# Narrow expert blocks multiply in fp32 on both column halves of the array, from the raw weights

## The chip, the cores and the metric

One core of one Trainium2 chip runs the kernel. The metric is the device time of one execution in microseconds (us). Of the kernel before there are three timed executions and one more that was profiled; all durations and start times below come from the profiled one.

## What is computed

The kernel is one decoder layer over 512 tokens of width 1024. It has a token-mixing part (attention and a spatial gate, some 440 us of the span), and then a mixture of experts, which is what the change touches:

```
logits = xt @ w_router + b_router            # 512 tokens, 32 experts
top_val, top_idx = lax.top_k(logits, 4)      # each token goes to 4 experts
hid = clamped_swiglu(xb @ w_gate_up[e] + b_gate_up[e])   # 1024 -> 2048 -> 1024
y   = hid @ w_down[e] + b_down[e]                        # 1024 -> 1024
out = segment_sum(y * row_w)                 # added back to the tokens
```

All weights are float32: 8 MB of `w_gate_up` and 4 MB of `w_down` for each expert. The gate is in the even columns of the 2048, the up part in the odd ones.

## The kernel before

**Blocks and pieces.** The 512 x 4 assignments are cut into blocks, each with one expert and either up to 128 tokens (wide) or up to 64 (narrow). `wide(b)` says which: blocks 0 to 2 and the even ones below 29 are wide, all others narrow. With these inputs there are 34 blocks, 18 of them narrow. A block's weights come in 12 pieces of 1 MB: pieces 0 to 7 are gate-up (128 rows of the contraction, 2048 columns), pieces 8 to 11 are down (two times 128 rows of the contraction, 1024 columns each).

**Steps.** The work is in steps, written out by hand for each engine (`block_step` of every engine). Step s does the gate-up product of block s (`step.now` says if it is wide) and the down product of block s-1 (`step.before`). Steps 3, 5, ... 29 have a narrow gate-up and a wide down product, steps 4, 6, ... 28 the reverse, and steps 30 to 33 are narrow in both. A last down product of block 33 follows. Steps 5 to 28 are a loop of 12 pairs.

**The way of a weight piece.** SyncE (SP) issues its transfer into one of 6 buffers `raw_b` (L473). ScalarE (ACT) copies it to `whi`, a rounded float32r (L884), VectorE (DVE) makes the rest `wlo = raw - whi` (L1324), and then the raw buffer is free and `low_made` lets SP issue the piece six further on (`wait_raw_free`). There are 4 pairs of `whi` and `wlo`. TensorE (PE) multiplies the float32r parts. For a wide block `three` (L1415 to L1417) makes hi x hi, hi x lo and lo x hi: 3 matmuls for each 512 columns. For a narrow block the stationary operand holds the high part of the 64 tokens in columns 0 to 63 and their low part in columns 64 to 127, so two matmuls (L1638, L1639) do it, and the sums of the tokens stand in two halves of the partitions of PSUM.

**Whole pieces.** Some pieces (`WHOLE`) are not split: PE multiplies them in fp32 straight from the raw buffer (`whole_gate_up` L1698, `whole_down` L1708), and the buffer is free when PE has used it. In steps with narrow gate-up and wide down these are pieces 2, 5 and 10, in the reverse steps piece 10, in the all-narrow steps 4, 6, 9 and 11. With 64 tokens such a matmul fills 64 of the array's 128 columns. Each fp32 matmul leaves two records in the trace, each with its own weight load.

**After the products.** For a narrow block ACT copies the upper half of the partitions (`fold`, L842; L863 and L952 for the down product) and DVE adds the lower half (L1289, L1314). DVE clamps, ACT makes the gate, DVE makes `hid` (L1307), PE turns `hid` and the gathered tokens with 8 transposes each (L1608). ACT makes their high part and, where needed, a plain copy for the whole pieces (`x_whole`, `h_whole`), DVE the low part. Biases are a matmul with a selecting stationary operand (L1645, L1658), 4 for gate-up and 2 for down. GpSimd (POOL) gathers the tokens of later blocks and scatters the results with an accumulating transfer into `acc_dram` (L593). ACT and DVE work up to two or three pieces ahead of PE, in an order written out by hand.

**Two places in the mixing part** are used below as well: `weigh` (L1510) multiplies in fp32 into one half of the partitions, and the loop at L1540 multiplies in fp32 into the lower and the upper half by turns.

Of the kernel before, what the change touches and what calls it, by code (L numbers as in the profile page):

```python
# [6 lines left out]
F32 = mybir.dt.float32  # L7
# [4 lines left out]
ALU = mybir.AluOpType  # L12
# [36 lines left out]
WHOLE = {(True, False): (10,), (False, True): (2, 5, 10), (False, False): (4, 6, 9, 11)}  # L49
# [4 lines left out]
def build(nc, x, mix_norm_g, w_in, w_attn_out, sgu_ln_g, sgu_ln_b, w_spatial, b_spatial, w_sgu_out, w_mix_out,  # L54
          ffn_norm_g, w_router, b_router, w_gate_up, b_gate_up, w_down, b_down, final_norm_g, out):
    ctx = ExitStack()
    with ctx:
# [142 lines left out]
        biasr = at(A0 + 119 * K, [2 * E, 3 * D], F32, "biasr")  # L200
        selh = at(A0 + 56 * K, [2 * E, P], F32R, "selh")
        seld = at(A0 + 56 * K + 512, [2 * E, P], F32R, "seld")
        nselh = at(A0 + 58 * K, [2 * E, P], F32R, "nselh")
        nseld = at(A0 + 58 * K + 512, [2 * E, P], F32R, "nseld")
        selt = at(A0 + 57 * K, [2 * E, BLOCKS], F32, "selt")
# [11 lines left out]
        bias = at(B0 + 36 * K, [2 * E, 3 * D], F32R, "bias")  # L217
        gu = at(B0 + 20 * K, [HALF, 2 * D], F32, "gu")
        part = at(A0 + 120 * K, [HALF, 2 * D], F32, "part")
        x_whole = at(A0 + 128 * K, [P, 2 * P], F32, "x_whole")  # L220
        h_whole = at(A0 + 129 * K, [P, 2 * P], F32, "h_whole")
# [49 lines left out]
        xt_made, ht_made = sem("xt_made"), sem("ht_made")  # L271
        gu_read, part_made, y_part_made = sem("gu_read"), sem("part_made"), sem("y_part_made")
# [37 lines left out]

        M0 = N_MIX
# [22 lines left out]
        gu_all = ps[:, 0:4, :].rearrange("p b c -> p (b c)")  # L334
        gu_two = gu[:].rearrange("p (c two) -> p two c", two=2)
# [5 lines left out]
        def whole(step):  # L341

            return WHOLE.get((step.now, step.before), ())

        def whole_x(step):

            return [j for j in whole(step) if j < GU_P]

        def whole_h(step):

            return [j - GU_P for j in whole(step) if j >= GU_P]

        def evenly(ks):

            return slice(ks[0], ks[-1] + 1, ks[1] - ks[0] if len(ks) > 1 else 1)

        def split_pieces(step):

            return [j for j in range(PER_E) if j not in whole(step)]

        def static_step(s):

            done = sum(PER_E - len(WHOLE.get((wide(b), wide(b - 1)), ())) for b in range(1, s))
            return Step(s, wide(s), wide(s - 1), wide(s - 2) if s >= 2 else None, wide(s + 1), done, done % SPLIT_B)
# [21 lines left out]
        def prior(step):  # L386
# [3 lines left out]
            return [j - PER_E for j in range(PER_E) if j not in WHOLE.get((step.before, step.past), ())]  # L390
# [1398 lines left out]
```

## Time and profile before

| | |
|---|---|
| median of 3 executions | 1650.13 us (1649.09 to 1652.57) |
| the profiled execution | 1651.59 us, span 1649.8 us |
| PE busy | 1565.9 us, 95% of the span |
| DVE busy | 1178.4 us, 71% |
| ACT busy | 967.5 us, 59% |
| weights and all else read from HBM | 478.57 MB |
| granted PE clock, mean | 0.983 of full speed |

The span is what the profiler sees from the first to the last instruction; 1.8 us of the execution lie outside it. The expert part runs from about 440 us to about 1626 us. "Busy" is the time in which at least one instruction of the engine was under way; for PE it includes instructions that overlap in the pipeline. The DMA share is the mean busy share of the core's 16 DMA engines.

### The profile page before, as it was taken

What the parts mean: (1) busy time and instruction counts of PE and PEld (TensorE: products, weight loads), DVE (VectorE), ACT (ScalarE), POOL (GpSimd) and SP (SyncE); (2) the same over time, 40 slices, a digit from 0 to 9 for tenths busy, and PEclk for the clock granted to TensorE, in tenths of its full rate; (3) what the DMA queues carried; (4) which work ended last, traced back from release to release, by engine and by line L of the source; (5) the groups of instructions that cost most, each with busy time, mean ns of one, the idle gap of its engine ahead of it and who ended that gap; (6) DMA issues with size and microseconds to landing.
All of it is one profiled execution on the core that took longest, in us unless ns stands there. A gap on an engine that the chain in (4) does not pass through costs nothing.

```text
span 1649.8 us, 19939 instructions
## 1 busy us (share of the span) xinstructions
PE 1565.9 (95%) x6831; PEld 1114.4 (68%) x6831; DVE 1178.4 (71%) x895; ACT 967.5 (59%) x824; POOL 213.0 (13%) x251
## 2 busy tenths in 40 slices
PE   6999999995899999999999999999999999999994
PEld 5997777894676766667676676666667676655443
DVE  3215555647787888887788887888887888866775
ACT  5234445235566666766667676666766677655553
POOL 1000000101111111211112112121111112111111
PEclk9999999997999999999999999999999999999996
DMA  7232123355699999999999999999999899899882
GB/s 236 78 102 77 51 73 112 106 205 217 243 346 357 381 367 368 379 367 393 354 366 382 367 385 360 371 371 364 372 368 387 346 363 375 360 361 349 345 332 105
DMA packets 99500, 488.36 MB, mean 296 GB/s; under 512 B 13286, under 2 KB 37350, under 8 KB 47168
## 3 DMA queue, kind: packets, MB, share of 16 engines
q1 hardware_dynamic: 90192, 464.84, 72.1%
q0 software_dynamic: 9264, 22.93, 5.3%
q8 instruction: 28, 0.46, 0.1%
q14 instruction: 16, 0.13, 0.0%
HBM read 478.57 MB, written 19.14 MB: 302 GB/s over the span
## 4 chain that ended last, share of the span: by engine, by line
PE 81%; DVE 8%; issue 5%; ACT 4%; DMA 2%; ACTq 0%; SPq 0%; DVEq 0%; POOLq 0%
PE ps L1415 13%; PE ps L1417 12%; PE ps L1416 12%; PE ps L1638 9%; PE ps L1639 8%; PE ps L1698 8%; PE ps L1708 6%; PE ps L1608 3%; DVE wlo L1324 3%; ACT whi L884 2%; PE ps L1645 2%; DVE hid L1307 1%; PE ps L1490 1%; PE ps L1510 1%; PE ps L1658 1%
## 5 line engine op out<-in xcount | busy, mean ns | idle before, releaser
L1324 DVE TENSOR_TENSOR wlo<-raw,whi 128x2048 fp32r<-128x2048 f32 x329 | 744.5, 2284 | 173.5 <-ACT whi L884 173.0
L884 ACT ACTIVATE whi<-raw 128x2048 fp32r<-128x2048 f32 x329 | 617.5, 1911 | 104.8 <-DMA raw<-in_w_gate_up 36.5
L1415 PE MATMUL ps<-whi,xth 128*128 128x512 f32 x512 | 206.8, 404 | 19.0 <-DVE xtl L1268 10.7
L1417 PE MATMUL ps<-whi,xtl 128*128 128x512 f32 x512 | 202.0, 395 | 0.0
L1416 PE MATMUL ps<-wlo,xth 128*128 128x512 f32 x512 | 201.8, 394 | 0.0
L1638 PE MATMUL ps<-whi,xth 128*128 128x512 f32 x432 | 177.0, 410 | 11.7 <-DVE wlo L1324 11.5
L1639 PE MATMUL ps<-wlo,xth 128*128 128x512 f32 x432 | 169.4, 392 | 0.0
L1415 PEld LDWEIGHTS ps<-whi,xth 128*128 128x128 f32 x512 | 97.6, 191 | 52.9 <-issue 16.6
L1698 PE MATMUL ps<-raw,x_whole 128*64 128x512 f32 x288 | 131.3, 598 | 0.0
L1708 PE MATMUL ps<-raw,h_whole 128*64 128x512 f32 (+1 forms) x280 | 126.9, 596 | 0.0
L974 DVE TENSOR_TENSOR wlo<-raw,whi 128x2048 fp32r<-128x2048 f32 x26 | 59.6, 2292 | 93.3 <-ACT whi L683 93.3
L1638 PEld LDWEIGHTS ps<-whi,xth 128*128 128x128 f32 x432 | 81.2, 188 | 66.3 <-issue 35.4
L1417 PEld LDWEIGHTS ps<-whi,xtl 128*128 128x128 f32 x512 | 97.4, 190 | 21.2
L1416 PEld LDWEIGHTS ps<-wlo,xth 128*128 128x128 f32 x512 | 97.5, 191 | 18.6
L590 POOL COPY cur_y<-xidx 64x1 int32 (+3 forms) x33 | 41.6, 1259 | 456.6 <-DVE yb L1314 264.2
L1415 PE MATMUL ps<-xnh,whi 128*128 128x512 f32 x224 | 89.5, 400 | 3.6 <-DVE xnl L990 3.6
L1639 PEld LDWEIGHTS ps<-wlo,xth 128*128 128x128 f32 x432 | 81.2, 188 | 15.1
L1638 PE MATMUL ps<-whi,hth 128*128 128x512 f32 x204 | 84.7, 415 | 5.3 <-DVE hth L1280 5.3
L1417 PE MATMUL ps<-xnh,wlo 128*128 128x512 f32 x224 | 88.0, 393 | 0.0
L1416 PE MATMUL ps<-xnl,whi 128*128 128x512 f32 x224 | 88.0, 393 | 0.0
L1698 PEld LDWEIGHTS ps<-raw,x_whole 128*64 128x64 f32 x288 | 36.5, 136 | 74.8 <-issue 74.6
L1708 PEld LDWEIGHTS ps<-raw,h_whole 128*64 128x64 f32 (+1 forms) x280 | 42.4, 157 | 65.5 <-issue 64.4
(318 smaller groups left out, 2465.6 us busy)
## 6 DMA issues: line engine op xcount, KB each, us to landing
raw<-in_w_gate_up SPq DMA_DIRECT2D x272, 1024.0 KB, 8.1
raw<-in_w_down SPq DMA_DIRECT2D x136, 1024.0 KB, 7.6
raw<-in_w_in SPq DMA_DIRECT2D x18, 1024.0 KB, 5.0
raw<-in_w_mix_out SPq DMA_DIRECT2D x4, 1024.0 KB, 4.8
x_in<-in_x SPq DMA_DIRECT2D x4, 512.0 KB, 5.5
raw<-in_w_attn_out SPq DMA_DIRECT2D x2, 1024.0 KB, 5.1
raw<-in_w_sgu_out SPq DMA_DIRECT2D x2, 1024.0 KB, 5.0
h<-in_x SPq DMA_DIRECT2D x1, 2048.0 KB, 9.0
```

Of the source, the lines that this page charges most:

```text
L590: nc.gpsimd.tensor_copy(cur_y[0:rows], xidx[0:rows, bass.ds(b, 1)]).then_inc(idx_copied, 1)
L884: nc.scalar.activation(whi_b[split_slot(step, j)][:], raw_b[j % RAW_B][:], ACT.Copy).then_inc(high_made, 1)
L974: nc.vector.tensor_tensor(wlo[n % SPLIT_A][:], raw[n % RAW_A][:], whi[n % SPLIT_A][:].bitcast(F32), ALU.subtract).then_inc(low_made, 1)
L1324: nc.vector.tensor_tensor(wlo_b[split_slot(step, j)][:], raw_b[j % RAW_B][:], whi_b[split_slot(step, j)][:].bitcast(F32), ALU.subtract).th ...
L1415: nc.tensor.matmul(out_ap, sta[0], mov[0], start=first, stop=False)
L1416: nc.tensor.matmul(out_ap, sta[0], mov[1], start=False, stop=False)
L1417: return nc.tensor.matmul(out_ap, sta[1], mov[0], start=False, stop=last)
L1608: return nc.tensor.transpose(t_ps[:, k * w:(k + 1) * w], src[0:w, cols], ident[0:w, 0:w])
L1638: nc.tensor.matmul(out_ap, hi, mov[0], start=first, stop=False)
L1639: return nc.tensor.matmul(out_ap, hi, mov[1], start=False, stop=False)
L1698: ins = nc.tensor.matmul(ps[0:w, q, :], x_whole[:, at_ * w:(at_ + 1) * w], raw_b[j % RAW_B][:, q * 512:(q + 1) * 512], start=False, stop=F ...
L1708: ins = nc.tensor.matmul(ps[0:w, 6 + q, :], h_whole[:, (2 * at_ + two) * w:(2 * at_ + two + 1) * w], raw_b[j % RAW_B][:, two * D + q * 512 ...
```

## The change

A narrow block no longer uses split weights at all. All its 12 pieces are multiplied in fp32 from the raw buffer, and both column halves of the array are used: the lower half of the stationary columns (partitions 0 to 63 of PSUM) makes the first half of the output columns, the upper half makes the second. Of each piece, first both products of one half are issued and then both of the other:

```
-WHOLE = {(True, False): (10,), (False, True): (2, 5, 10), (False, False): (4, 6, 9, 11)}
+PACKED = {(True, False): range(GU_P, PER_E), (False, True): range(GU_P), (False, False): range(PER_E)}

+            def packed_gate_up(step, j):
+                wait_landed(pe, step.s, j)
+                for half in range(2):
+                    for q in range(2):
+                        cols = slice((2 * half + q) * 512, (2 * half + q + 1) * 512)
+                        ins = nc.tensor.matmul(ps[half * HALF:(half + 1) * HALF, q, :], x_nar[:, j, :], raw_b[j % RAW_B][:, cols],
+                                               start=(j == 0), stop=False)
+                ins.then_inc(piece_used, 1)

+            def packed_down(s, i, slot):
+                wait_landed(pe, s, slot)
+                for half in range(2):
+                    for two in range(2):
+                        k = 2 * i + two
+                        cols = slice(two * D + half * 512, two * D + (half + 1) * 512)
+                        ins = nc.tensor.matmul(ps[half * HALF:(half + 1) * HALF, 6, :], h_nar[:, k % 4, k // 4, :],
+                                               raw_b[slot % RAW_B][:, cols], start=(k == 0), stop=False)
+                ins.then_inc(piece_used, 1)
```

The wide blocks have no whole piece any more: piece 10 of the steps with a wide down product is split like the others. The operands of the narrow blocks are plain fp32 copies, made by ACT in two parts:

```
+                    for ready, k in ((xth_made, 0), (xtl_made, KD // 2)):
+                        nc.scalar.activation(x_nar[:, k:k + KD // 2, :], ..., ACT.Copy).then_inc(ready, 1)
...
+                    for ready, k in ((hth_made, 0), (htl_made, 2)):
+                        nc.scalar.activation(h_nar[:, k:k + 2, :, :], ..., ACT.Copy).then_inc(ready, 1)
```

The gate-up sums of a narrow block now lie on all 128 partitions (512 gate and 512 up columns), so the fold, the additions of DVE and `part` are gone; DVE clamps 128x512 twice out of PSUM, the gate and `hid` are 128x512, and `turn_hidden` is 4 transposes of 128x128 in place of 8 of 64 rows. The down result is copied by two activations of ACT, without DVE:

```
+            def narrow_rows(dst, signal):
+                nc.scalar.activation(dst[0:HALF, 0:512], ps[0:HALF, 6, :], ACT.Copy, scale=cur_w[0:HALF, 0:1])
+                nc.scalar.activation(dst[0:HALF, 512:D], ps[HALF:P, 6, :], ACT.Copy, scale=cur_w[HALF:P, 0:1]).then_inc(signal, 1)
```

The biases of a narrow block take 2 matmuls for gate-up and 1 for down; for that the bias table gets a second copy on partitions 64 to 127 (four more transfers by POOL, two more copies of ACT, two more subtractions of DVE, once), and the selecting tiles reach over 128 partitions. The written order of ACT and DVE is new:

```
+                highs(step, (3, 4, 5, 6))
+                hidden_high(s - 1, step.before)
+                highs(step, (7, 8, 9, 10))
+                tokens_high(s + 1, step.after)
+                highs(step, (11,))
+                gated(s, step.now)
+                highs(following(step), (0, 1, 2))
+                rows(s - 1, step.before, weights)
```

`highs` leaves packed pieces out. DVE has the same order with `lows`, `hidden_low` and `tokens_low` (both only for wide blocks), then both clamps, piece 11 and `hidden`. The order of PE, SP and POOL is that of before; a raw buffer of a packed piece is free when PE has used it.

## Rows read from the trace of the kernel before

**Rows 1.** The page's first part: busy time of each engine.
```profile
PE 1565.9 (95%) x6831; PEld 1114.4 (68%) x6831; DVE 1178.4 (71%) x895; ACT 967.5 (59%) x824; POOL 213.0 (13%) x251
```

**Rows 2.** Windows: length, busy time and records of each engine, clock, DMA share, GB/s.
```profile
715.00:725.00 10.00, 10.00 (x36) 5.54 (x35) 10.00 (x6) 7.30 (x7) 0.00 (x0) 1.00 0.63 252
725.00:785.00 60.00, 59.06 (x246) 41.48 (x245) 47.40 (x27) 39.46 (x29) 11.45 (x12) 1.00 1.01 392
1520.70:1557.50 36.80, 33.92 (x119) 18.14 (x119) 25.06 (x15) 21.34 (x18) 5.87 (x6) 1.00 0.89 345
```

**Rows 3.** Chain that ended last, 700 to 850: start, length, what.
```profile
699.58 0.43 PE ps L1415
...
716.16 3.58 PE ps L1708 x8
...
770.15 0.43 PE ps L1415
```

**Rows 4.** Waits of SP's queue, 500 to 1600: us, times, longest.
```profile
SPq L473 <- DVE wlo L1324: 340.3, 172, 4.4
SPq L473 <- PE ps L1708: 295.8, 33, 9.9
SPq L473 <- PE ps L1698: 201.0, 35, 7.1
```

**Rows 5.** Timeline of PE over one pair: start, length, line, shapes, records, idle before.
```profile
712.23 0.50 PE L1638 MATMUL ps<-whi,hth 128*128 128x512 f32 x1
...
722.36 0.50 PE L1638 MATMUL ps<-whi,xth 128*128 128x512 f32 x1
...
742.08 1.20 PE L1645 MATMUL ps<-bias,nselh 64*128 64x512 f32 x4
743.21 1.09 PE L1608 MATMUL ps<-ident,xgat 128*128 128x128 f32 x8
744.06 0.48 PE L1415 MATMUL ps<-whi,hth 128*128 128x512 f32 x1
...
755.87 0.73 PE L1658 MATMUL ps<-bias,seld 64*128 64x512 f32 x2
757.23 0.49 PE L1415 MATMUL ps<-whi,xth 128*128 128x512 f32 x1 [0.64 <-DVE xtl L1268]
...
768.98 1.17 PE L1608 MATMUL ps<-ident,hid 64*128 64x64 f32 x8
```

**Rows 6.** Timeline of PE, single records at the change from L1510 to L1540.
```profile
266.89 0.38 PE L1510 MATMUL ps<-probT,v 128*64 128x256 f32 x1
266.90 0.32 PE L1540 MATMUL ps<-wspT,vv 128*64 128x128 f32 x1
267.11 0.38 PE L1510 MATMUL ps<-probT,v 128*64 128x256 f32 x1
267.33 0.32 PE L1540 MATMUL ps<-wspT,vv 128*64 128x128 f32 x1
267.43 0.27 PE L1510 MATMUL ps<-probT,v 128*64 128x128 f32 x1
```

**Rows 7.** Line 1540: records, duration in ns (min/median/max), first and last start.
```profile
L1540 PE MATMUL ps<-wspT,vv x64: 272/273/324, 266.9 to 270.9; 128*64 128x128 f32 x64
```

**Rows 8.** SP's transfers at line 473: us from issue to landing.
```profile
DMA to landing us min/median/max: 4.6/8.0/13.7
```

**Rows 9.** Timeline of SP in the narrow steps.
```profile
1520.70 16.37 SPq L473 DMA_DIRECT2D raw<-in_w_gate_up  x8
...
1557.51 16.39 SPq L473 DMA_DIRECT2D raw<-in_w_gate_up  x8
```

**Rows 10.** Timeline of PE and ACT, last down product and what follows.
```profile
1609.54 1.05 PE L1608 MATMUL ps<-ident,hid 64*128 64x64 f32 x8
1625.46 0.73 PE L1658 MATMUL ps<-bias,nseld 64*128 64x512 f32 x2
...
1628.86 1.06 ACT L954 ACTIVATE yh<-gu 64x1024 fp32r<-64x1024 f32 x1 [1.46 <-DVE gu L1314]
```

More of the change, by code:

```diff
@@ L389, in prior @@
                 return [j - PER_E for j in range(PER_E)]
-            return [j - PER_E for j in range(PER_E) if j not in WHOLE.get((step.before, step.past), ())]
+            return [j - PER_E for j in range(PER_E) if j not in PACKED.get((step.before, step.past), ())]
         def split_slot(step, j):
@@ L407, in wait_raw_free @@
         def wait_raw_free(eng, step, j):
-            if j in whole(step) or j < 0 and j not in prior(step):
+            if j in packed(step) or j < 0 and j not in prior(step):
                 eng.wait_ge(piece_used, stream(step.s, j) + 1)
@@ L877, in loop_high @@
             def loop_high(step, j):
-                if j in whole(step):
+                if j in packed(step):
                     return
@@ L910, in block_step @@
             def block_step(step, weights):
                 s = step.s
-                for j in range(PER_E):
-                    ahead(step, j + 2)
-                    if j == 4:
-                        if whole_h(step):
-                            whole_hidden(s - 1, step.before, whole_h(step))
-                        hidden_high(s - 1, step.before)
-                    if j == 8:
-                        if not step.now:
-                            fold(s, step.past)
-                        if whole_x(following(step)):
-                            whole_tokens(s + 1, step.after, whole_x(following(step)))
-                        tokens_high(s + 1, step.after)
-                    if j == (10 if step.now else 11):
-                        gated(s, step.now)
@@ L927, in block_step @@
-                rows(s - 1, step.before, weights, step.now)
+                highs(step, (3, 4, 5, 6))
[6 more added lines that the diff above has]
+                rows(s - 1, step.before, weights)
             def set_by(b):
@@ L1334, in _, with lows @@
[L1334 to L1360 removed]
+            def lows(step, js):
+                for j in js:
+                    if j not in packed(step):
+                        dve.wait_ge(high_made, split_count(step, j))
+                        nc.vector.tensor_tensor(wlo_b[split_slot(step, j)][:], raw_b[j % RAW_B][:],
+                                                whi_b[split_slot(step, j)][:].bitcast(F32), ALU.subtract).then_inc(low_made, 1)
@@ new lines, in _, with block_step @@
+            lows(static_step(1), (0, 1))
+            gate_up(0, True)
+            tokens_low(1)
+            hidden(0, True)
+            lows(static_step(1), (2,))
+            def block_step(step):
+                s = step.s
+                lows(step, (3, 4, 5, 6))
+                if step.before:
+                    hidden_low(s - 1)
+                lows(step, (7, 8, 9, 10))
+                if step.after:
+                    tokens_low(s + 1)
+                gate_up(s, step.now)
+                lows(step, (11,))
+                hidden(s, step.now)
+                lows(following(step), (0, 1, 2))
```

328 lines of the change are left out of this document (104 added, 224 removed).

## The prediction
> **What bounds the kernel now.** Read the busy shares first: PE 95%, DVE 71%, ACT 59% [rows 1]. Then take one pair of steps out of the loop. In the chain of waits the same place in two successive pairs (the first product after the narrow block's hidden values are turned) stands at 699.58 and 770.15, so a pair lasts 70.6 us [rows 3]. The timeline of PE shows the products of that pair back to back, with one wait worth naming, 0.64 us before the wide gate-up [rows 5]. So PE sets the pace of the pair. But the transfers are close behind. The windows show the DMA engines at share 1.01 and 392 GB/s for 60 us and at 0.63 for 10 us [rows 2]: per pair they are idle for 10 x 0.37 = 3.7 us and busy for about 67 us. In that idle time SP stands at full raw buffers; its longest waits, 9.9 us, are for the whole down pieces [rows 4]. In the all-narrow steps (36.8 us each [rows 9]) PE is busy 33.9 us and the DMA share is 0.89, that is 32.8 us [rows 2]. The question is thus twofold: how fast does PE become, and how much of that lies above the floor that the transfers set.
>
> **PE with the two halves.** An fp32 matmul of 512 columns is two records. Eight of them, one whole piece, take 3.58 us on one half of the array [rows 3], so a record takes 0.44 us (one unit). A packed piece is 8 records too, in the order A A A A B B B B (A and B are the halves). Three prices are possible. If the halves never overlap, the piece takes 8 units, 3.5 us. If a record can start only after every record issued before it has started, only the last record of one half overlaps with the first of the other: starts at units 0, 1, 2, 3, 3, 4, 5, 6 and the next piece's first at 6, so 6 units, 2.6 us. If each half has a queue of its own, the halves run side by side: 4 units, 1.8 us.
>
> Rows of the mixing part decide between these. At 266.89 us the upper half works through products of L1510. Three more records wait behind that one, and its starts go on at 267.11 and 267.43. Yet the first product of L1540, issued after all of these and meant for the lower half, starts at 266.90 [rows 6]. It overtook three older records of the other half. The next one for the lower half starts at 267.33, just when only three records (one of L1510, two of L1540) were left waiting behind the one running in the upper half. This looks like three records waiting per half beside the one that runs, and a group of four is exactly what the changed order hands to each half: the four of A go in, the four of B go in beside them, and A's next four enter as its own move up. The throughput agrees: from 267.33 on, some 60 records of 128 columns start within 3.6 us, 0.06 us each [rows 6, 7], while one half alone needs 0.22 us for 256 columns, or 0.11 for 128 [rows 6]. I take 4 units, 7.2 us for four pieces with a changeover of 0.1 at either end; the ends 1.8 and 3.5 us per piece I keep for the rivals.
>
> The Trainium skill says otherwise (TensorE: Matmul & The Clock Gate, Part 3: Packing small matmuls, The mechanism): matmuls are "pc-monotone in start AND end", with no reordering; by that rule a piece would be 2.6 us. The start at 266.90 ahead of 267.11 and 267.43 does not agree with it, so I follow the row and keep the rule as a rival.
>
> **The pair on PE, part by part** [rows 5]:
> - Narrow gate-up, 8 pieces (two of them whole): 742.08 - 722.36 = 19.7, less 0.85 for eight transposes (744.06 - 743.21), is 18.9 us. After: 2 x 7.2 = 14.4. -4.5.
> - Narrow down with its bias: 722.36 - 712.23 = 10.1. After: 7.2 and one bias record of about 0.4, 7.6. -2.5.
> - Wide down: 755.87 - 744.06 = 11.8, of which 3.6 for the whole piece, so a split one costs 2.74. After, four split: 11.0. -0.8.
> - Narrow gate-up bias: 1.13, halved: -0.5. Narrow `turn_hidden`: 770.15 - 768.98 = 1.17 [rows 3] to about 0.45: -0.6 (with the changeover). The wait of 0.64 goes, as DVE now makes the token's low part before the clamps and no fold stands ahead: -0.6.
> Sum: -9.5, so PE would need 61 us for the pair. The splits removed (8 of 20 per pair) take load off ACT and DVE, which were no bound.
>
> **What is late next: the transfers.** The bytes of a pair are unchanged, so the 67 us of busy DMA remain, and PE at 61 falls below them. PE will now stand and wait for raw weights in the narrow stretches. A second loop is almost as long. The narrow pieces hold their raw buffers until PE has used them. In a step with wide gate-up the buffers of pieces 8 to 11 come free only when PE is past the wide product. Follow it once around: piece 8 of the narrow gate-up step lands; copy and subtraction, 4.2 us; PE does four wide down pieces (11.0), eight wide gate-up pieces (22), turns and biases (2.5), and the first packed down piece (1.8), with some 2 us of waits for the split pieces at its start: 39. Then the freed buffer's transfer, at best 4.6 us and 5.5 as it will have company [rows 8], and six more transfers at 67 / 24 = 2.8, 17. Sum 66. Two loops of 67 and 66 that share the same buffers will rarely both run without a gap; I add 1.2 us and take 68.2 us for a pair, -2.4. The bounds: 66 if the transfers speed up a little with less traffic of ACT and DVE (the same 1 MB pieces show both 4.6 and 13.7 us [rows 8]), and 70.6 if the gaps eat it all.
>
> Steps 3 to 29 are 13.5 pairs: -2.4 x 13.5 = -32.
> Steps 30 to 33: PE needs 12 x 1.8 + about 2.5 = 24, the transfers 32.8; with a gap, 33.8 instead of 36.8. -3.0 x 4 = -12.
> The end: from the turn of the last hidden values to the last bias 1625.46 + 0.73 - 1609.54 = 16.7 us [rows 10], two of the four pieces being split late. After: ACT first copies the y of block 32 (1.3), the turn (0.5), two copies of `h_nar` (0.9), 7.2 of PE, 0.4 of bias: 10.3, or about 11 by the last transfers. -5.5. Behind it ACT, DVE and ACT took 1628.86 - 1626.2 = 2.7 us to the start of `yh`; two copies of 64x512 by ACT alone take about 1.4. -1.2.
> The start: four more small transfers, two more copies on ACT and two more subtractions on DVE for the biases. They lie beside PE's last mixing products; if that cover is thin they cost 3 us, if it holds nothing. I take +1.
> Wide steps 1 and 2 don't change. POOL's part is the same but for broader selecting tiles, issued 10 us and more ahead of their use: 0.
>
> Sum: -32 - 12 - 5.5 - 1.2 + 1 = about -50. Against the profiled execution 1651.6 (span 1649.8 and 1.8 around it) that is 1602. The median of the runs shown is 1.5 us lower: **1601 us**.
>
> **Rivals.**
> *Only the seams overlap* (6 units; 15%). Every start waits for all earlier starts, as the quoted rule has it. Four pieces are 25 units, 11.0 us. Pair: gate-up +3.1, down with bias +1.3, the rest -2.5 as above: +1.9, x 13.5 = +26; PE is the bound and the transfers are covered. Narrow steps: 22 + 11 + 2.2 = 35.2, -6. End: -3 and -1, start +1. Sum +17: 1667, slower. It decides as soon as a packed piece costs more than about 2.4 us, where the pair reaches 70.6 again. For it: the order AAAABBBB has only two changes of half per piece, and L1540 alternates after two records, so a queue just one record shorter than I read would show first here. Against: the overtaking record.
> *No overlap* (8 units; 4%). Four pieces 14.1 us: pair +11, x 13.5 = +150, narrow steps +7.5 each, +30, end nothing: about 1830. Against it speaks the 0.06 us of L1540.
> *The gain is lost in the buffers* (15%). PE is fast, but SP finds its buffers taken in the wide stretch and empty in the narrow one, and the pair stays at 70. Then only the narrow steps, the end and a fifth of the pairs' gain are left: -12 - 7 + 1 - 8 = -26, 1625. For it: the two loops above are equally long, and a landing takes 8.0 us in the median [rows 8], not 5.5. Against: before, SP's idle time was all waiting for PE and DVE [rows 4], and PE now frees the buffers of pieces in half the time.
> *The transfers themselves get faster* (8%): pairs at 66, narrow steps at 32.5: -62 - 17 - 6 = 1565.
>
> **Numbers.** The forecast (pairs from 67 to 69.5) has 58%, its own range is 1585 to 1618. Faster by over 0.2% (what a measurement of this kernel can tell from no change): 58 + 15 + 8 = 81%, less 1 for a buffer case that ends at nothing: 80%. Within 0.2%: 3%. Slower: 17%, nearly all of it the seams case (a price between 1.8 and 2.6 falls between these). The range leaves out the two slow rivals' ends and part of the fast one: 1573 to 1643.
>
> **What would show it.** In the profile after: packed records in groups of four pieces within 7.2 us when nothing waits, and starts of one half's records inside the other half's group (4 units), or 11.0 (6 units), or 14 (8). The DMA share of the loop near 1.0 and a pair of 67 to 69.5 us; PE's busy share falls, and idle time with a DMA as releaser appears ahead of narrow gate-up products. DVE down to about half the span. SP's waits for PE's packed down pieces shorter than 9.9 us. If PE stays without a gap while the pair is 72 or more, the halves don't overlap as read; if the DMA share stays at 0.95 with PE waiting, it is the buffers. A granted clock that falls to 1.2 GHz in the narrow stretches, where PE now stands idle between pieces, would double a piece to 3.5 us and push the pair above my range.

## The result: 1561 us, 5.4% faster, and where the time went

The kernel after takes 1561.09 us (median of four runs, 1559.64 to 1564.34), the kernel before beside it 1651.35. The ratio is 0.9457, with a 95% interval from 0.9436 to 0.9477. That is 40 us less than the forecast and below the whole range. The profiled execution of after took 1559.64, its span 1557.9.

First the page of after: busy time of each engine, two lines of the group list (line, engine, operation, shapes, count | busy us, mean ns | idle before and its releaser), and SP's two transfer lines (count, KB each, median us to landing).

```profile
PE 1427.3 (92%) x6761; PEld 967.5 (62%) x6761; DVE 767.5 (49%) x679; ACT 658.5 (42%) x668; POOL 206.5 (13%) x255
...
L1268 DVE TENSOR_TENSOR wlo<-raw,whi 128x2048 fp32r<-128x2048 f32 x184 | 417.4, 2295 | 154.4 <-ACT whi L876 153.6
...
L1570 PE MATMUL ps<-raw,x_nar 128*64 128x512 f32 x1152 | 266.1, 600 | 22.5 <-DMA raw<-in_w_gate_up 22.2
...
raw<-in_w_gate_up SPq DMA_DIRECT2D x272, 1024.0 KB, 10.5
raw<-in_w_down SPq DMA_DIRECT2D x136, 1024.0 KB, 12.1
```

Against [rows 1] DVE fell from 1178 to 768 us and ACT from 968 to 659: each narrow split piece has lost its copy and its subtraction. PE still shows 92%, but 1152 packed records hold it for 266.1 us, 0.23 us each, where one half's record took 0.44 [rows 3]. And now a DMA releases it.

A good ruler for all kernels of this study is POOL's gather of the token rows (`xgat`), once per step, where a step's gate-up ends. Of after, the timeline of POOL (start, length, what) at steps 2, 28, 29, 30, 31 and 32:

```profile
498.81 1.06 POOL L572 DMA_INDIRECT xgat<-hn_dram,cur_x  x1 [0.81 <-POOL cur_x L569]
...
1367.70 1.07 POOL L572 DMA_INDIRECT xgat<-hn_dram,cur_x  x1 [0.80 <-POOL cur_x L569]
1392.09 1.00 POOL L572 DMA_INDIRECT xgat<-hn_dram,cur_x  x1 [0.80 <-POOL cur_x L569]
1426.20 1.00 POOL L572 DMA_INDIRECT xgat<-hn_dram,cur_x  x1 [0.79 <-POOL cur_x L569]
1458.20 1.00 POOL L572 DMA_INDIRECT xgat<-hn_dram,cur_x  x1 [0.79 <-POOL cur_x L569]
1488.57 1.00 POOL L572 DMA_INDIRECT xgat<-hn_dram,cur_x  x1 [0.79 <-POOL cur_x L569]
```

The same gathers of before start at 500.10, 1419.14, 1450.44 and so on. Thirteen pairs lie between those of steps 2 and 28. The table has every stretch (us), and what the prediction made of it:

| stretch | before | after | difference | predicted |
|---|---|---|---|---|
| up to step 2's gather | 500.1 | 498.8 | -1.3 | +1 |
| 13 pairs | 919.0 (70.7 each) | 868.9 (66.8 each) | -50.2 | -31 |
| step 29 | 31.3 | 24.4 | -6.9 | -1.2 |
| steps 30 to 33 | 148.6 (36.8 in the loop) | 126.4 (34.1, 32.0, 30.4, 29.9) | -22.2 | -12 |
| end | 50.8 | 39.4 | -11.3 | -6.7 |
| sum | 1649.8 | 1557.9 | -91.9 | -50 |

One pair of after on PE answers to [rows 5] (timeline: start, length, line, shapes, records, idle before and its releaser):

```profile
700.03 0.65 PE L1529 MATMUL ps<-ident,xgat 64*128 64x64 f32 x8
700.61 7.14 PE L1596 MATMUL ps<-raw,h_nar 128*64 128x512 f32 x32
707.67 0.49 PE L1578 MATMUL ps<-bias,nseld 128*128 128x512 f32 x1
708.10 7.14 PE L1570 MATMUL ps<-raw,x_nar 128*64 128x512 f32 x32
715.17 1.22 PE L1529 MATMUL ps<-ident,hid 128*128 128x128 f32 x8
716.32 3.70 PE L1570 MATMUL ps<-raw,x_nar 128*64 128x512 f32 x16
720.47 1.94 PE L1570 MATMUL ps<-raw,x_nar 128*64 128x512 f32 x8 [0.45 <-DMA raw<-in_w_gate_up]
...
729.80 0.80 PE L1336 MATMUL ps<-whi,hth 128*128 128x512 f32 x1 [3.36 <-DVE wlo L1268]
...
767.84 0.65 PE L1529 MATMUL ps<-ident,xgat 64*128 64x64 f32 x8
```

A group of 32 packed records, four pieces, takes 707.67 - 700.61 = 7.06 us: four units of 0.44 us for each piece. Where PE has caught up with the transfers it takes a piece as it lands (1.94 us, after a wait of about 0.5 for the DMA). The one long wait, 3.36 us, is for the first split piece of the wide down, and PE starts the wide down slowly behind it.

Windows of after (length, busy time and records of PE, PEld, DVE, ACT, POOL, granted clock, DMA share, GB/s): the pairs, two of the last narrow steps, and two stretches behind that wait.

```profile
514.00:1360.00 846.00, 789.95 (x3516) 510.51 (x3513) 448.78 (x257) 389.99 (x331) 148.55 (x150) 0.97 0.99 393
1426.00:1488.50 62.50, 51.32 (x226) 15.48 (x224) 3.96 (x6) 7.38 (x19) 6.81 (x12) 1.00 1.01 415
730.00:732.00 2.00, 2.00 (x5) 1.61 (x6) 2.00 (x1) 1.52 (x1) 0.62 (x1) 0.50 0.96 401
736.00:738.00 2.00, 2.00 (x10) 1.62 (x10) 2.00 (x3) 1.51 (x2) 0.00 (x0) 1.00 0.95 371
```

SP's waits between 500 and 1500 us, where [rows 4] showed before (what it waited for: us in total, times, longest):

```profile
SPq L459 <- DVE wlo L1268: 360.5, 158, 4.3
SPq L459 <- PE ps L1570: 208.3, 129, 8.4
SPq L459 <- PE ps L1596: 185.2, 64, 9.1
```

The narrow steps now move 415 GB/s where they moved 345 [rows 2]. The window of the pairs, 514 to 1360 us, showed 369 GB/s before and 393 after. At 730 the granted clock stands at 0.50 (1.2 GHz), at 736 at 1.00 (2.4 GHz) again: 5 records in 2 us against 10.

### The profile page after: what moved, and what is told of

The parts are those of the page before. It is cut to its first block, busy times and chain, and to the rows that moved or that the text cites. A ratio compares the mean times of both kernels' runs of the same rounds, so it can differ in the third digit from the quotient of the medians.

```text
span 1557.9 us, 18896 instructions
## 1 busy us (share of the span) xinstructions
PE 1427.3 (92%) x6761; PEld 967.5 (62%) x6761; DVE 767.5 (49%) x679; ACT 658.5 (42%) x668; POOL 206.5 (13%) x255
## 3 DMA queue, kind: packets, MB, share of 16 engines
q0 software_dynamic: 9424, 23.33, 5.8%
## 4 chain that ended last, share of the span: by engine, by line
PE 73%; DMA 17%; DVE 6%; ACT 3%; issue 1%; SPq 0%; ACTq 0%; DVEq 0%; POOLq 0%
PE ps L1336 18%; PE ps L1337 17%; PE ps L1338 17%; DMA raw<-in_w_down 14%; PE ps L1596 7%; PE ps L1570 7%; DMA raw<-in_w_gate_up 3%; DVE wlo L1268 2%; ACT whi L876 2%; PE ps L1529 1%; PE ps L1411 1%; PE ps L1431 1%; PE ps L1556 1%; PE ps L1578 1%; DMA raw<-in_w_in 1%
## 5 line engine op out<-in xcount | busy, mean ns | idle before, releaser
L1268 DVE TENSOR_TENSOR wlo<-raw,whi 128x2048 fp32r<-128x2048 f32 x184 | 417.4, 2295 | 154.4 <-ACT whi L876 153.6
L876 ACT ACTIVATE whi<-raw 128x2048 fp32r<-128x2048 f32 x184 | 350.4, 1914 | 173.9 <-DMA raw<-in_w_down 123.7
L1570 PE MATMUL ps<-raw,x_nar 128*64 128x512 f32 x1152 | 266.1, 600 | 22.5 <-DMA raw<-in_w_gate_up 22.2
L1336 PE MATMUL ps<-whi,xth 128*128 128x512 f32 x512 | 205.0, 400 | 6.4 <-DVE wlo L1079 3.3
L1337 PE MATMUL ps<-wlo,xth 128*128 128x512 f32 x512 | 201.6, 394 | 0.0
L1570 PEld LDWEIGHTS ps<-raw,x_nar 128*64 128x64 f32 x1152 | 86.4, 136 | 177.6 <-issue 110.6
L1596 PE MATMUL ps<-raw,h_nar 128*64 128x512 f32 x576 | 130.4, 598 | 7.2 <-DMA raw<-in_w_down 5.3
L1337 PEld LDWEIGHTS ps<-wlo,xth 128*128 128x128 f32 x512 | 97.5, 190 | 19.5
L1337 PE MATMUL ps<-wlo,hth 128*128 128x512 f32 x256 | 107.4, 420 | 0.0
L1338 PE MATMUL ps<-whi,htl 128*128 128x512 f32 x256 | 106.6, 417 | 0.0
L942 DVE TENSOR_TENSOR wlo<-raw,whi 128x2048 fp32r<-128x2048 f32 x26 | 59.6, 2292 | 93.4 <-ACT whi L671 93.4
## 6 DMA issues: line engine op xcount, KB each, us to landing
raw<-in_w_gate_up SPq DMA_DIRECT2D x272, 1024.0 KB, 10.5
```

Of the source, the lines that this page charges most:

```text
L876: nc.scalar.activation(whi_b[split_slot(step, j)][:], raw_b[j % RAW_B][:], ACT.Copy).then_inc(high_made, 1)
L942: nc.vector.tensor_tensor(wlo[n % SPLIT_A][:], raw[n % RAW_A][:], whi[n % SPLIT_A][:].bitcast(F32), ALU.subtract).then_inc(low_made, 1)
L1268: nc.vector.tensor_tensor(wlo_b[split_slot(step, j)][:], raw_b[j % RAW_B][:], whi_b[split_slot(step, j)][:].bitcast(F32), ALU.subtract).th ...
L1336: nc.tensor.matmul(out_ap, sta[0], mov[0], start=first, stop=False)
L1337: nc.tensor.matmul(out_ap, sta[0], mov[1], start=False, stop=False)
L1338: return nc.tensor.matmul(out_ap, sta[1], mov[0], start=False, stop=last)
```

## The experiments

Two questions were open. Do the halves run side by side for the reason that the prediction gave? And where do the 40 us come from that it did not see: do the transfers run faster when ACT and DVE read less, or had the removed splits held the kernel before?

**1. Undo the expensive part of the work, keep the splits (light_before).** In the kernel before, the narrow split pieces lose their `wlo` product and keep copy and subtraction, so the output lacks the low part of those weights:

```diff
-    nc.tensor.matmul(out_ap, hi, mov[0], start=first, stop=False)
-    return nc.tensor.matmul(out_ap, hi, mov[1], start=False, stop=False)
+    return nc.tensor.matmul(out_ap, hi, mov[0], start=first, stop=False)
```

> The kernel before, with the product with wlo of every narrow split piece left out (half of its narrow split products), everything else in place, all splits of ACT and DVE too. PE's work in a pair falls by about 9 x 0.9 = 8 us to some 62 us, as in the changed kernel. Theory 1 (the floor of the transfers was lower than I read it: a DMA share of 0.89 also counts transfers that start and end alone; saturated they move 422 GB/s): pair 66.5 to 68 us, all-narrow steps 31 to 33 us, total about 1585 to 1600. Theory 2 (the copies of ACT and subtractions of DVE slow the transfers, and only the changed kernel is rid of them): the DMA rate stays near 392 GB/s or below wherever ACT and DVE work, pair 68 to 70 us, narrow steps 33 to 35 us, total 1610 to 1625.

Measured: 1616.51 us, ratio 0.9786 (0.9764 to 0.9808). The gathers of steps 2 and 28 start at 498.10 and 1397.38, a pair of 69.2 us; steps 31 to 33 take 34.5, 36.0 and 35.1. So with TensorE relieved, something near 69 us takes over that the kernel after doesn't have. PE's relief alone brings 34 of the 90 us. These are about the numbers of theory 2, but its reason, slower transfers, is refuted by the next experiment; experiment 9 shows another.

**2. Put traffic back into the kernel after (extra_traffic).** Eight more ACT copies and eight more DVE additions of 128x2048 in each step of the last loop, on buffers that nothing uses there (VectorE's loop below is run twice in a step, and ScalarE has one like it):

```diff
+    for i in range(4):
+        nc.vector.tensor_tensor(wlo_b[i % 3][:], wlo_b[3][:].bitcast(F32), wlo_b[3][:].bitcast(F32), ALU.add).then_inc(extra_dve, 1)
...
```

> The changed kernel, with 8 more copies of ACT (128x2048, some 1.9 us each) and 8 more additions of DVE (128x2048, 2.3 us each) in each of the three all-narrow steps of the last loop, on tiles that nobody uses there. Theory 1 (saturated transfers don't mind): narrow steps stay at 30 to 32 us, DMA rate 415 to 422 GB/s, total +0 to +3 us against the changed kernel's 1561. Theory 2: the rate falls to about 385 GB/s while they run, each of the three steps +2 to +3 us, total +6 to +9 us.

Measured: 1564.36 us, ratio 0.9477 (0.9462 to 0.9493), an interval that overlaps the one of after. Steps 31 to 33, which hold the additions, take 31.99, 30.35 and 29.89 us against 32.00, 30.37 and 29.88. The window of steps 31 and 32:

```profile
1424.80:1487.00 62.20, 50.93 (x225) 15.54 (x222) 22.47 (x15) 29.93 (x31) 11.96 (x12) 1.00 1.02 417
```

DVE went from 4 to 22 us and ACT from 7 to 30, and the DMA engines still moved 417 GB/s. The reads of ACT and DVE didn't slow the transfers here: the mechanism of the rival "the transfers themselves get faster" falls, although its 1565 us was the nearest number.

**3. Sixteen records for one half in a row (runs4).** The narrow gate-up takes four pieces at a time, first all 16 records of the lower half, then 16 of the upper:

```diff
-    wait_landed(pe, step.s, j)
+    RUN = 4
+    if j % RUN:
+        return
+    for i in range(j, j + RUN):
+        wait_landed(pe, step.s, i)
     for half in range(2):
+        for i in range(j, j + RUN):
...
```

> The changed kernel, but in the narrow gate-up product the order is: of four pieces all products of the lower half (16 records), then all of the upper half (16 records). Queue theory with three records waiting per half beside the running one: the upper half can start when the lower one has four left, so a group of four pieces lasts 12 + 16 = 28 units of 0.44 us, 12.3 us. If a half's queue is unlimited: 16 units, 7.1 us. If only the seams overlap: 31 units, 13.6 us. In the changed kernel the group takes 7.1 us. The total rises where PE becomes the bound again: by queue theory some 40 to 80 us.

Measured, in a single execution: 1793.03 us, a pair of 80.0 us (gathers 496.97 and 1537.46), narrow steps of 41 to 44. Its timeline of PE for one group of 32 records, whole, up to 1638.0, and from 1638.0:

```profile
1631.43 13.66 PE L1575 MATMUL ps<-raw,x_nar 128*64 128x512 f32 x32 [4.92 <-DMA raw<-in_w_gate_up]
...
1631.43 6.74 PE L1575 MATMUL ps<-raw,x_nar 128*64 128x512 f32 x12 [4.92 <-DMA raw<-in_w_gate_up]
...
1638.00 1.08 PE L1575 MATMUL ps<-raw,x_nar 128*64 128x512 f32 x4
```

Twelve records start one by one until 1637.57. From 1638.00 starts come in twos (1638.00 and .01, 1638.43 and .49, 1638.86 and .92, 1639.29 and .35), four times, then one by one again. The records don't name their half, but where one half works alone a record starts every 0.43 us, never two at a time, so the second of the twos is the 17th record. The upper half thus starts when exactly three records are left waiting behind the one that runs in the lower half, and four records of each half overlap. It is the three that were read from [rows 6].

The 13.66 us must not be read by themselves: 31 units, the price if only the seams overlap, would be 13.6 too. The first four records start 0.85 to 0.91 us apart, at a granted clock of 0.50 (1631 to 1633 us) and 0.69 (to 1635), which adds 1.4 us; the rest are 28 units, as the twos say.

That the three places belong to each half by itself is not shown. One room of three for both halves together gives the same 28 units here, the same 20 for eight in a row and the same full overlap for four and two in a row.

The total missed its expectation: it rose by 232 us, not by 40 to 80. The longer groups explain some 5 us each, two in a pair and two in a narrow step; PE also has to wait until all four pieces have landed, 4.92 us before the group shown.

**4. Eight in a row (runs2).** The same edit with `RUN = 2`.

> The kernel after, with two pieces (8 records) of one column half ahead of 8 of the other in the narrow gate-up group. Each half takes its own line of waiting records; the run with 16 in a row showed that the other half starts when three of them are left waiting behind the one that runs. Theory Q (three may wait per half): of each 8 records of one half the first 4 run alone (4 units of 0.43 us), the last 4 beside records of the other half, so a group of 32 records, standing in memory, takes about 8 + 8 + 8 + 8 less 4 at each of three seams = 20 units, 8.6 us, in place of 7.1. Rival U (waiting room has no such small limit, and 16 in a row was slow for another reason): 7.1 us. Rival N (overlap only at a seam's one record): 29 units, 12.5 us. The pair of steps: 67.5 to 69 us by Q, 66.8 by U, 72 or more by N.

Measured, in a single execution: 1559.51 us. Of PE, the group and what precedes the wide down:

```profile
708.89 8.97 PE L1575 MATMUL ps<-raw,x_nar 128*64 128x512 f32 x32
...
739.82 0.50 PE L1336 MATMUL ps<-whi,hth 128*128 128x512 f32 x1 [1.04 <-DVE wlo L1268]
```

The group took 20 units as the theory of three waiting records says (8.6 us and the tail of the last record). But the pair did not become longer: 66.5 us (499.13 to 1363.87). PE's two us per four pieces went into time in which it had waited; the wait of 3.36 us is gone, and with it the low clock. Two groups in a pair make 4 us that PE had to spare in the kernel after. The expectation was right for the group and wrong for the pair.

**5. Halves by turns (alternate).** Each piece's matmuls go A, B, A, B, so its records go A A B B A A B B, in gate-up and down alike:

```diff
-    for half in range(2):
-        for q in range(2):
+    for q in range(2):
+        for half in range(2):
...
```

> The changed kernel with the halves by turns (A A B B A A B B in records) in place of A A A A B B B B. By the queue theory both orders keep both halves full: groups of four pieces 7.0 to 7.1 us, total the same within 3 us. If the changed order lost overlap at its seams, this one would be faster by more than that.

Measured: 1560.73 us, ratio 0.9452 (0.9436 to 0.9467), a pair of 67.0. The same as after within the intervals, and a group of 32 takes 7.09 us: runs of four fit in the waiting room and cost nothing against runs of two.

**6. Only one half (one_half).** The same packed products, all written to the lower half of the array:

```diff
-    ins = nc.tensor.matmul(ps[half * HALF:(half + 1) * HALF, q, :], x_nar[:, j, :], raw_b[j % RAW_B][:, cols],
+    ins = nc.tensor.matmul(ps[0:HALF, 2 * half + q, :], x_nar[:, j, :], raw_b[j % RAW_B][:, cols],
...
```

The columns that belong to the upper half are missing from the result.

> The changed kernel, but both halves' products of every narrow piece are written to partitions 0 to 63 (other banks), so only the lower column half works; number, size and order of the matmuls are the same, and the upper partitions of the narrow blocks hold nothing useful. If the gain comes from the halves running side by side, a group of four pieces takes 32 units, 14.0 us, in place of 7.1; PE is the bound of every pair (61 + 21 = 82 us) and of the narrow steps (about 45 us): total 1561 + 13.5 x 15 + 4 x 13.5 + 7 = about 1825 us. If it came mainly from the missing splits, the total would stay below 1650.

Measured, in a single execution: 1812.17 us, a pair of 80.2, narrow steps of 41 to 44, and 13.95 us for a group of 32 records (from 750.59 us). Without the second half fp32 from the raw weights is 10% slower than before, so the change pays only with both halves at work.

**7. The floor of the transfers (light_after).** The kernel after with the high-by-high product alone in the wide pieces, so that PE is no bound; the wide blocks' low parts are missing:

```diff
-    ins = three(ps[:, q, :], (xth[:, j, :], xtl[:, j, :]), (whi_b[s][:, cols], wlo_b[s][:, cols]), j == 0, False)
+    ins = nc.tensor.matmul(ps[:, q, :], xth[:, j, :], whi_b[s][:, cols], start=(j == 0), stop=False)
...
```

> The changed kernel with two of the three products of every wide split piece left out: PE's work in a pair falls from 61 to about 39 us, all copies and subtractions remain. It shows the transfers' own floor. My step took 67 us of busy DMA per pair: then the pair stays at 66.8 us. If the floor is 26.3 MB at 422 GB/s, 62.4 us, plus 2 us for scatters, the pair falls to 63 to 65 us and the total by 25 to 50 us. All-narrow steps stay at 30 to 31.6 us.

Measured, in a single execution: 1535.84 us, a pair of 65.0 (492.30 to 1337.33), steps 31 to 33 of 31.4, 30.8 and 30.3. Windows of the pairs:

```profile
514.00:1337.00 823.00, 625.54 (x2264) 301.45 (x2263) 447.89 (x258) 388.23 (x333) 158.25 (x152) 0.83 1.00 401
```

With PE busy three quarters of the time and a DMA share of 1.00 the pair stays at 65.0 us: that is the transfers' floor with this traffic, not 67.

**8. Fewer scattered rows (scatter2).** `scatter` writes 2 rows instead of a block's full count, so most of the blocks' results don't arrive:

```diff
-    scatter(b, copies, rows)
+    scatter(b, copies, 2)
```

> The changed kernel, but each scatter of a block's result moves 2 rows of it in place of 64 or 128 (the other rows are not added). It tests why a pair's transfers run at 393 to 401 GB/s and those of the narrow steps at 415. If the scatters (wide ones above all) cost the rest: dips of the rate after L581 vanish, the rate in the pairs rises to 410 or more, a pair falls by 1 to 2.3 us, total -15 to -30 us. If ACT's and DVE's traffic costs it: rate and pair as in the changed kernel, total -3 to 0 us.

Measured: 1539.78 us, ratio 0.9318 (0.9303 to 0.9334), a pair of 65.5. The software queue moved 15.23 MB in place of 23.33. At the 423 GB/s of an undisturbed window of this run (below) those 8.1 MB are 19 us, and 21 were gained. So the scatter costs about its bytes, on a path that the transfers now fill. The rate over the pairs did not rise to the 410 GB/s that were expected; it stayed at 393 (514 to 1350 us), with fewer bytes in less time. In the second window DVE and ACT are busy nearly throughout, and the rate stays:

```profile
700.00:715.00 15.00, 15.00 (x72) 6.16 (x69) 1.22 (x1) 2.39 (x3) 1.87 (x3) 1.00 1.02 423
...
730.00:745.00 15.00, 15.00 (x66) 11.91 (x65) 14.53 (x8) 12.74 (x9) 5.31 (x3) 1.00 1.01 422
```

**9. Splits without their length (light_before_short).** The kernel of experiment 1, with the subtraction of the narrow split pieces cut to 128 of 2048 columns; their `wlo` was in no product there:

```diff
-    nc.vector.tensor_tensor(wlo_b[split_slot(step, j)][:], raw_b[j % RAW_B][:], ...
+    w = PIECE if (step.now if j < GU_P else step.before) else 128
+    nc.vector.tensor_tensor(wlo_b[split_slot(step, j)][:, 0:w], raw_b[j % RAW_B][:, 0:w], ...
```

> The lighter kernel of before (no wlo product of the narrow split pieces), and in those pieces the subtraction that makes wlo covers 128 columns in place of 2048; wlo there is not used in a product, so nothing else of the values moves. It tests what holds that kernel at 69.2 us per pair of steps and about 35 us per narrow step, where the kernel after needs 66.8 and about 31. Theory S (VectorE's subtractions, some 2.3 us for each split piece, free the raw buffers late and so hold back the transfers): the pair falls to 67 to 68 us, the narrow steps to 32 to 33, the run to about 1585 to 1595 us. Rival C (ScalarE's copies and the order in which pieces are fed hold it): the pair stays at 69, the narrow steps at 34 to 36, the run within 5 us of 1616.

Measured: 1559.81 us, ratio 0.9434 (0.9417 to 0.9452). The pair is 66.3 us (501.19 to 1363.52), steps 31 to 33 take 34.8, 30.2 and 29.0. It is the time of the kernel after, with the written order and ACT's copies of before in place. So shorter subtractions on VectorE are enough for what the change gained beyond PE's relief, and they bring more than either theory expected.

The trace shows how they held the kernel. First light_before (timeline of DVE, then two windows), then the same two views of light_before_short at the same place:

```profile
710.67 2.29 DVE L1324 TENSOR_TENSOR wlo<-raw,whi 128x2048 fp32r<-128x2048 f32 x1 [1.11 <-ACT whi L884]
712.88 1.22 DVE L1287 TENSOR_SCALAR gm<-ps 128x1024 f32<-128x1024 f32 x1
714.02 2.28 DVE L1324 TENSOR_TENSOR wlo<-raw,whi 128x2048 fp32r<-128x2048 f32 x1
716.22 1.22 DVE L1293 TENSOR_SCALAR um<-ps 128x1024 f32<-128x1024 f32 x1
```

```profile
710.00:715.00 5.00, 5.00 (x14) 1.97 (x14) 4.33 (x3) 3.30 (x3) 0.32 (x1) 1.00 0.70 249
...
725.00:730.00 5.00, 5.00 (x22) 2.94 (x21) 4.05 (x3) 2.45 (x4) 4.17 (x2) 1.00 0.65 208
```

```profile
705.07 0.29 DVE L1325 TENSOR_TENSOR wlo<-raw,whi 128x128 fp32r<-128x128 f32 x1 [1.11 <-ACT whi L884]
705.28 1.22 DVE L1287 TENSOR_SCALAR gm<-ps 128x1024 f32<-128x1024 f32 x1
```

```profile
705.00:710.00 5.00, 5.00 (x15) 1.91 (x14) 3.15 (x5) 4.92 (x7) 0.00 (x0) 1.00 0.79 298
710.00:715.00 5.00, 5.00 (x16) 2.22 (x15) 2.72 (x3) 4.28 (x3) 0.18 (x1) 1.00 0.99 408
```

At the seam of a step DVE works without a gap, by turns on a subtraction of 2.29 us and on the block's own operations of 1.22 us (clamps, hidden values, result). Two things become late by it. A raw buffer comes free with its subtraction: two of them come 3.3 us apart (716.3 and 719.6), where a piece of 1 MB at 423 GB/s takes 2.5. And PE can't start the next gate-up before DVE has clamped the last one out of PSUM. In light_before, PE's waits (514 to 1390 us) and one of its rows, SP's waits over the same stretch, and SP's issues around this seam:

```profile
PE ps L1638 <- DVE um L1293: 25.4, 12, 2.1
...
717.57 1.20 PE L1638 MATMUL ps<-whi,xth 128*128 128x512 f32 x4 [2.12 <-DVE um L1293]
...
721.54 4.50 PE L1697 MATMUL ps<-raw,x_whole 128*64 128x512 f32 x8
...
SPq L473 <- PE ps L1707: 187.3, 25, 7.8
...
700.42 19.71 SPq L473 DMA_DIRECT2D raw<-in_w_gate_up  x7
726.21 6.93 SPq L473 DMA_DIRECT2D raw<-in_w_down  x4
```

The clamp `um` stands behind a subtraction and holds PE for 2.1 us in each of the 12 pairs; in light_before_short that wait is gone. Behind it PE runs at a granted clock of 0.67 (720 to 725 us), and its whole piece, the next to free a raw buffer, lasts 4.50 us in place of 3.65. SP issues nothing from 720 to 726.21 for want of that buffer, and the share falls to 0.65. The other dip, 0.70, is a wait of 7.8 us for a whole down piece of PE; with short subtractions it stands there too (0.79, a wait of 9.8 us). So DVE held the kernel mostly by way of PE. Over the pairs the granted clock is 0.95 in light_before and 0.99 in light_before_short; how the 2.9 us per pair divide into waits, clock and late buffers is not settled.

**10. The same cut in the kernel before (before_short).** All products stay, those with `wlo` of narrow split pieces use old values beyond 128 columns.

> The kernel before with one cut alone: in the narrow split pieces the subtraction that makes wlo covers 128 columns in place of 2048. The wlo product stays (on columns whose values are old), so TensorE has all its work. In the lighter kernel the same cut took 57 us, where leaving out the product had taken 34 before it. Theory A (the two costs add: VectorE's subtractions stand in a row with the block operations at a step's seam and hold back the raw buffers whatever TensorE does): about 1590 to 1600 us, the pair 67.5 to 69. Theory M (each is masked by the other: TensorE, busy 99% of the pairs, keeps them at 70 whatever VectorE does, and only narrow steps and the seams gain): the pair stays at 69.5 to 70.7 and the run at 1615 to 1640 us.

Measured: 1635.91 us, ratio 0.9909 (0.9890 to 0.9928). The pair stays at 70.7 (498.12 to 1417.22); the narrow steps fall from 36.8 to 33.5, and in them PE's 11.5 us of waits for a narrow `wlo` (before, 1450 to 1599 us) are gone. Its window of the pairs:

```profile
514.00:1360.00 846.00, 834.81 (x3360) 569.94 (x3359) 479.72 (x383) 566.60 (x420) 96.05 (x141) 1.00 0.95 370
```

PE is busy 98.7% and the rate is 370 GB/s as before. So in the pairs each limit hides the other, as theory M says, while in the narrow steps DVE's splits cost time already in the kernel before. The four kernels together, pair and run against the kernel before beside each:

| | subtractions of full length | cut |
|---|---|---|
| `wlo` product in narrow pieces | 70.7 us, 0 | 70.7 us, -14.8 |
| without it | 69.2 us, -34.2 | 66.3 us, -92.9 |

Each alone brings 15 and 34, both together 93. Some 44 us belong to neither alone.

**11. One step further (whole_down).** In steps whose gate-up is narrow, the wide block's down pieces are also multiplied in fp32 from the raw weights, with all 128 rows at once, so that no piece of such a step is split:

```diff
-PACKED = {(True, False): range(GU_P, PER_E), (False, True): range(GU_P), (False, False): range(PER_E)}
+PACKED = {(True, False): range(GU_P, PER_E), (False, True): range(PER_E), (False, False): range(PER_E)}
...
+    ins = nc.tensor.matmul(ps[:, 6 + q, :], h_full[:, k, :],
+                           raw_b[j % RAW_B][:, two * D + q * 512:two * D + (q + 1) * 512], start=(k == 0), stop=False)
...
```

> A version meant to beat the changed kernel: in the steps with narrow gate-up and wide down product, the wide down pieces too are multiplied in fp32 from the raw buffer (one matmul of 128 columns, 3.5 us a piece in place of 2.74), so that no piece of these steps is copied and subtracted. PE's work in a pair rises from 61 to 64.3 us, but the wait of 3.4 us for the first split piece and the slow clock behind it go. With the transfers' own floor at 65.0 us a pair: 65.5 to 66.5 us against 66.8, total -5 to -18 us. If the missing cover on PE decides (it frees raw buffers at 3.5 us each, slower than they land): pair 67 to 68, total 0 to +15.

Measured: 1544.76 us (1543.11 to 1547.99), ratio 0.9350 (0.9335 to 0.9366), a pair of 65.7. It beats both kernels and leaves no part of the work out. Its timeline of PE in place of the wait of 3.36 us, and the window of the pairs:

```profile
728.79 13.90 PE L1648 MATMUL ps<-raw,h_full 128*128 128x512 f32 x32
```

```profile
514.00:1360.00 846.00, 823.25 (x3380) 465.40 (x3378) 325.11 (x195) 298.78 (x297) 109.57 (x155) 1.00 1.00 398
```

The fp32 pieces cost PE more (13.90 us for four, where the prediction's sum has 11.0 for four split ones), yet the kernel wins 16 us over after. With it DVE is out of the path at the seam, the low clock does not occur in the pairs (1.00 in place of 0.97), and the rate is 398 GB/s; which of these brings how much is not separated.

## Why the prediction was wrong

**Right: the halves.** A piece of 1.8 us was forecast and 1.77 measured (7.06 for four). The reading behind it, three records that may wait beside the one that runs, is what runs4 and runs2 show, where both rivals on record for them (only the seams, no limit) give other counts; alternate and one_half give its two ends. Only that each half has three places of its own stays open (experiment 3). In runs4 the upper half's first record, issued as the 17th, starts at 1638.01, while the lower half's 14th starts at 1638.43. The rule of the Trainium skill that the prediction weighed (TensorE: Matmul & The Clock Gate, Part 3: Packing small matmuls, The mechanism), starts and ends in program order, is not what these records show across two halves.

**Right: PE's load.** 61 us per pair were forecast; busy in the pairs' window are 789.95 of 846 us, 62.4 of a pair of 66.8. The stretch at the low clock is more than the excess: a dozen records start 0.43 us apart in place of 0.23 (730 to 735 us). The prediction had named a low clock, but in another place: it came behind the wait for a split wide piece, not between narrow ones, and no narrow piece was doubled. What it costs is not separated: runs2 is without it, has 4 us more of PE's work in a pair and takes the same time.

**Wrong: "the 67 us of busy DMA remain" and the 1.2 us above.** The floor was taken from the DMA share, 1.00 less 3.7 us of idle per pair. The share is no measure of how much the engines could still take: in [rows 2] the narrow step has share 0.89 at 345 GB/s, and the same steps of after have 1.01 at 415; the 60 us of before with share 1.01 moved 392 GB/s where others with that share moved 423. light_after put the floor at 65.0 us per pair and about 31 per narrow step (forecast 32.8). The bytes over the highest rate would have been the better sum for a narrow step: 12 pieces of 1.049 MB over 423 GB/s are 29.8 us. For a pair they err the other way: light_after moved 401 GB/s in its 65.0 us, 26.1 MB, which at 423 are 61.6. The floor lay between the two sums. After is at 66.8, 1.8 above it, where the sum had 1.2 above 67. On the 13 pairs the errors make 19 us, on step 29 another 6, on steps 30 to 33 10.

**Wrong: the splits removed "take load off ACT and DVE, which were no bound".** The sum put this at nothing. DVE at 71% looked free. Its work was bunched at the seams, where it made PE's next gate-up late and, by that and directly, the raw buffers. In the narrow steps it was a bound even in the kernel before: before_short takes 148.6 - 134.0 = 14.6 us off steps 30 to 33. In the pairs it stood right behind PE: light_before, with PE busy 64.8 us of a pair (791.7 of 846 us in the window of the pairs), stays at 69.2 us per pair and 35 per narrow step, and only the cut subtraction brings it to 66.3. The profile had the hint: DVE was busy for 10.00 of 10.00 us in just the window in which the DMA share fell to 0.63 [rows 2]. (SP's total wait for DVE's `wlo` was no hint: it is 340.3 us before [rows 4] and 360.5 after.) The prediction put that window down to PE's whole down piece. In the kernel before that was so (SP waits 9.6 us for it there, and before_short leaves the pairs at 70.7), but it is DVE that would have been late next.

**Wrong in size: the end.** From the last turn to the last bias 10.1 us were measured and 10.3 to 11 forecast. Behind it, 1.2 us fell away up to `yh`, as forecast, and 0.8 more by the end of the span. The bias came 6.5 us sooner after the last turn, where the sum took 5.5. The other 2.8 us lie between the last gather and the last turn (10.5 us before, 7.7 after): the down pieces of the last full step, which the sum had in none of its terms. The timelines of PE and ACT of after, where [rows 10] showed before:

```profile
1526.17 0.63 PE L1529 MATMUL ps<-ident,hid 128*128 128x128 f32 x4
1528.72 7.13 PE L1596 MATMUL ps<-raw,h_nar 128*64 128x512 f32 x32 [1.91 <-ACT h_nar L823]
1535.78 0.51 PE L1578 MATMUL ps<-bias,nseld 128*128 128x512 f32 x1
...
1537.80 1.06 ACT L922 ACTIVATE yh<-y_last 64x1024 fp32r<-64x1024 f32 x1
```

The start was forecast 1 us longer and came out 1.3 shorter. That is no finding: the gather of step 2 starts at 496.86 us in extra_traffic, whose program is the same up to there, and at 498.81 in after.

**The rivals.** Seams only, no overlap and lost in the buffers all fell. "The transfers themselves get faster" was nearest with 1565, by luck: extra_traffic and scatter2 refute its reason. The rate of the transfers did not depend on ACT and DVE; they were only started sooner.

**Open.** How much of the 40 us belongs to the floor alone and how much to the splits alone was not separated: each hides the other. Why after stays 1.8 us per pair above light_after is not settled. whole_down and scatter2 each take most of it away, one through the split chain, the other through bytes.

## What to carry to other kernels

An engine with a third of its time free can still hold the kernel, where its queue mixes long work of one kind with the short operations that another engine waits for; look at its busy time in just the windows in which the transfers dip, and price a removed operation there, not by its share. Then ask whose wait ends last in that window: here SP waited for PE, and PE for DVE. Where two limits lie close together, changes that each bring little alone can bring much together, so test both at once. Take a transfer floor as a range, from bytes over the highest rate in the trace up to the busy DMA time, and measure it with a kernel in which the engines are light. Records of this length were best fed to the two halves of the array in runs of at most four.

## What the runs showed of the hardware

- Records of the second column half of TensorE started once no more than three fp32 records waited behind the one that ran in the first: runs of 4 overlap fully (7.06 us per 32 records), runs of 8 take 8.97, runs of 16 13.66 (1.4 of it from the low clock), one half alone 13.95.
- In undisturbed stretches of 15 us the DMA engines moved 422 to 425 GB/s (scatter2; before from 700 to 715 us), and DVE busy for 14.53 of the 15 us beside them did not change that.
- A DMA share of 0.89 stood for 345 GB/s [rows 2], one of 1.01 for anything from 392 to 425.
- Behind the wait of 3.36 us the granted clock of after stood at 0.50 from 730 to 734 us; behind the wait of 1.04 us in runs2 it stayed at 1.00 (740 to 746 us).
